# Norms and loads of a two-layer mixer network: start reordered, a layer-norm pair from unbiased tiles, reciprocals moved ahead of attention

**Trace summary.** The page is one execution under the profiler, slowest core; times in us unless marked ns, Lnnn a source line. Parts: engine busy times, 40 slices in busy tenths (PEclk is TensorE's granted clock), DMA queues, the critical chain, the costliest instruction groups (busy, mean ns, idle before and its releaser), DMA issues.

```text
span 2868.5 us, 37586 instructions
## 1 busy us (share of the span) xinstructions
PE 2682.8 (94%) x15602; PEld 2128.4 (74%) x15602; DVE 1548.2 (54%) x2252; ACT 1028.1 (36%) x1529; POOL 18.3 (1%) x38
## 2 busy tenths in 40 slices
PE   7999799979999999999999999999997888999997
PEld 4655475568888777787888887888875587788886
DVE  6785828585334554634742446424465766553344
ACT  3344434443223354224422334322345432432222
POOL 0100000000000000000000000000000000000000
PEclk9999899999999999899999999999999899899999
DMA  7811121123232231112223232233222100232322
GB/s 304 293 52 45 44 96 52 44 73 95 90 110 76 86 95 45 31 35 69 81 86 112 88 96 89 85 107 96 82 95 66 52 4 3 60 109 85 114 77 71
DMA packets 71304, 243.31 MB, mean 85 GB/s; under 512 B 7904, under 2 KB 8160, under 8 KB 70112
## 3 DMA queue, kind: packets, MB, share of 16 engines
q1 hardware_dynamic: 66240, 222.04, 24.4%
q0 software_dynamic: 4896, 18.88, 1.8%
HBM read 238.79 MB, written 2.10 MB: 84 GB/s over the span
## 4 chain that ended last, share of the span: by engine, by line
PE 84%; DVE 9%; ACT 4%; issue 2%; DMA 1%; DVEq 0%; ACTq 0%
PE bank L398 83%; DVE weights_low L2090 1%; ACT work L1446 1%; DMA work<-w_ada 1%; DVE work L2073 1%; ACT weights_high L1516 1%; DVE work L2254 1%; PE bank L603 1%; DVE residual L2073 1%; DVE rstd L2080 0%; DVE work L2144 0%; ACT normed L1446 0%; ACT silu_gate L1446 0%; DVE softmax_stats L2321 0%; DVE work L2288 0%
## 5 line engine op out<-in xcount | busy, mean ns | idle before, releaser
L398 PE MATMUL bank<-normed,weights_high 128*128 128x512 f32 x4848 | 1542.5, 399 | 44.2 <-ACT normed L1446 38.7
L398 PEld LDWEIGHTS bank<-normed,weights_high 128*128 128x128 f32 x4848 | 914.9, 191 | 277.0 <-issue 83.5
L398 PE MATMUL bank<-normed,weights_low 128*128 128x512 f32 x2424 | 957.9, 395 | 0.0
L2090 DVE TENSOR_TENSOR weights_low<-ring,weights_high 128x1024 fp32r<-128x1024 f32 (+2 forms) x431 | 483.6, 1125 | 507.7 <-ACT weights_high L1516 504.4
L1516 ACT ACTIVATE weights_high<-ring 128x1024 fp32r<-128x1024 f32 (+2 forms) x431 | 420.7, 979 | 904.8 <-PE bank L398 904.3
L398 PEld LDWEIGHTS bank<-normed,weights_low 128*128 128x128 f32 x2424 | 463.4, 191 | 98.3
L398 PE MATMUL bank<-hidden,weights_high 128*128 128x512 f32 x1408 | 433.7, 389 | 0.0
L398 PEld LDWEIGHTS bank<-hidden,weights_high 128*128 128x128 f32 x1408 | 264.3, 188 | 54.9
L2465 DVE TENSOR_TENSOR silu_gate<-bank,rstd 128x512 f32<-128x512 f32 x176 | 120.7, 690 | 329.2 <-PE bank L398 329.2
L398 PE MATMUL bank<-hidden,weights_low 128*128 128x512 f32 x704 | 273.9, 389 | 0.0
L398 PE MATMUL bank<-work 64*64 64x64 f32 (+6 forms) x1600 | 146.1, 315 | 7.3 <-ACT work L1446 3.5
(11 more groups left out here) (259 smaller groups left out, 1849.1 us busy)
## 6 DMA issues: line engine op xcount, KB each, us to landing
ring<-w_k SPq DMA_DIRECT2D x303, 512.0 KB, 3.5
ring<-w_d SPq DMA_DIRECT2D x64, 384.0 KB, 3.0
ring<-w_d SPq DMA_DIRECT2D x64, 320.0 KB, 2.9
work<-w_ada POOLq DMA_DIRECT2D x32, 512.0 KB, 5.5
work<-w_shift SPq DMA_DIRECT2D x4, 1024.0 KB, 14.2
work<-w_ada SPq DMA_DIRECT2D x7, 512.0 KB, 18.8
constants<-cst_in SPq DMA_DIRECT2D x1, 2112.0 KB, 19.6
residual<-x_in SPq DMA_DIRECT2D x4, 512.0 KB, 6.9
```

The costliest lines, as they stand in the source:

```text
L398: return pe.matmul(o, lhsT, rhs, start=start, stop=stop, skip_group_check=True)
L2090: ve.tensor_tensor(WL[:, u % SPLIT, 0:w], RING[:, u % SLOTS, 0:w], WH[:, u % SPLIT, 0:w].bitcast(F32), ALU.subtract).then_inc(unit_split, 1)
```

**Starting point.**

- median of 3 runs: 2875.97 us (2873.81 to 2876.95)
- the profiled execution: 2870.33 us, span 2868.5 us, granted TensorE clock 0.967
- TensorE matmul busy: 2682.8 us (94%)
- VectorE busy: 1548.2 us (54%)
- ScalarE busy: 1028.1 us (36%)
- DMA: 243.31 MB, mean 85 GB/s, 304 and 293 GB/s in the first two of 40 slices
- chain that ended last: PE 84%, DVE 9%, ACT 4%, issue 2%, DMA 1%

**Task.**

```python
for l in range(DEPTH):                       # DEPTH = 2
    shift, scale, gate = split(c @ w_ada[l] + b_ada[l])
    h = layer_norm(x, LN_EPS) * (1 + scale) + shift
    gq, gk, gv, ... = split(h @ w_in[l])     # 22 units of 128 features here
    q = rope(rms_norm(q, q_gain[l])); k = rope(rms_norm(k, k_gain[l]))
    # attention, short convolution, Fourier mix, each gated; y = concat @ w_out[l]
    x = layer_norm(ALPHA * x + (1 + gate) * y, LN_EPS) * ln_g[l] + ln_b[l]
```

**Modification.**

- Start: transfers of the first weight units are interleaved with those of `w_shift`; `lru_lambda` (small vectors of the second block) leaves the head of VectorE's queue for a later feed-forward stage; PE takes the first quarter of the shift rows before the sums of squares; ScalarE loads the square-root table first; VectorE's reciprocal stands after one weight split, not three.
- Gate chunks of the second layer (8 of 32) are loaded and reduced in the second layer's projection, one for each unit, and no longer in the first layer's, which now has three for each unit, not four.
- Heads: each of the five key and query tiles gets a whole root and a reciprocal of its own while the units 8 to 12 run; before, four shared one, were spread by a `pick` matmul, and the fifth had its own. The half turn of the rotation is a matmul with a permutation, not a shuffle on VectorE, and all rotations now stand ahead of the attention steps.
- Layer-norm pair: squares and sums of the second norm are taken from tiles without the bias `ln_b` (its offset from its mean goes in as the square's bias); ScalarE adds the bias later, behind the normed tiles. Two of the eight squares are summed by PE. Subtractions of the mean are dealt among the scalings, and two weight splits move behind.

The diff, cut:

```diff
@@ -360,10 +361,10 @@
-            for u in range(LEAD):
-                load(u, "k", u)
...
                 sp.dma_start(BIG[:, 32 + 4 * i:36 + 4 * i, :], w_shift[:, 4 * i:4 * i + 4, :]).then_inc(shift_in[i], 16)
+                if i < LEAD:
+                    load(i, "k", i)
@@ -383,13 +384,27 @@
             pool.wait_ge(w_loaded[SLOTS - 1], 16)
-            for m in range(4 * KT):
-                pool.wait_ge(*dve_done("ada", 1 + (m - 4) // KT, (m - 4) % KT) if m >= 4 else dve_done("ada", 0, m))
-                pool.dma_start(ada_chunk(m), w_ada[1 + m // KT][:, 2 * (m % KT):2 * (m % KT) + 2, :]).then_inc(ada_in[m % 4], 16)
-            for l in range(DEPTH):
+            def modulation_loads(a, b):
+                for m in range(a, b):
+                    if m < 4:
+                        pool.wait_ge(*dve_done("ada", 0, m))
+                    elif m == GATE1:
+                        pool.wait_ge(*dve_done("res", 0, KT - 1))
+                        pool.dma_start(BIG[:, 22:24, :], c_in).then_inc(c_again_in, 16)
+                    elif m < GATE1 or m >= GATE1 + 4:
+                        pool.wait_ge(*dve_done("ada", 1 + (m - 4) // KT, (m - 4) % KT))
+                    pool.dma_start(ada_chunk(m), w_ada[1 + m // KT][:, 2 * (m % KT):2 * (m % KT) + 2, :]).then_inc(ada_in[m % 4], 16)
+            def dft_load(l):
...
                 pool.dma_start(BIG[:, 32:36, :], dft_in).then_inc(dft_in_s, 16)
+            modulation_loads(0, GATE1)
+            dft_load(0)
+            modulation_loads(GATE1, 4 * KT)
+            dft_load(1)
@@ -493,15 +508,25 @@
-            def layer_norm(norm, after):
+            def layer_norm(norm):
...
                     step(mm(PS[6][:], cst("onesD"), tile(0)), "mean", norm)
+                    shift_rows(0)
...
                 elif norm[0] == "ln":
-                    mean_over_features(norm, "mean", lambda k: X[:, k, :], PS[6], after)
+                    for k in range(KT):
+                        pe.wait_ge(*dve_done("xn", ("pln", 0), k))
+                        ins = mm(PS[0][:], cst("onesD"), X[:, k, :], start=(k == 0), stop=(k == KT - 1))
+                        if k == KT - 1:
+                            step(ins, "mean", norm)
+                        if k in (6, 7):
+                            pe.wait_ge(*act_done("sq", norm, k - 1))
+                            mm(PS[7][:], cst("onesD"), tile(k - 1), start=(k == 6), stop=False)
                     pe.wait_ge(*dve_done("qsum", norm))
-                    step(mm(PS[7][:], cst("onesD"), tile(0)), "ms", norm)
+                    mm(PS[7][:], cst("onesD"), tile(0), start=False, stop=False)
+                    pe.wait_ge(*act_done("sq", norm, KT - 1))
+                    step(mm(PS[7][:], cst("onesD"), tile(KT - 1), start=False), "ms", norm)
@@ -534,8 +559,6 @@
                             pe.wait_ge(tile_copied, c0 + j - 3)
-                        elif j >= FILLING:
-                            pe.wait_ge(*dve_done("rn", l, 3))
@@ -543,19 +566,13 @@
                     pe.wait_ge(*act_done("rsq", l, i))
-                    if i < 4:
-                        ins = mm(PS[6][32 * i:32 * i + 32, :], cst("blk64")[:, 32:96:2], tile(17 + i))
-                    else:
-                        ins = mm(PS[7][:], cst("blk64"), tile(17 + i))
-                    step(ins, "rms", l, i)
-                def pick(i):
-                    if i < 2:
-                        pe.wait_ge(*dve_done("roots", l))
-                        pe.wait_ge(*act_done("rsd", l, 4))
-                    else:
-                        pe.wait_ge(*dve_done("rn", l, i - 2))
-                    step(mm(PS[6 + i % 2][:], cst("pick")[:, col(i)], tile(17)), "pick", l, i)
+                    step(mm(PS[6][:], cst("blk64"), tile(17 + i)), "rms", l, i)
+                def rot(i):
+                    pe.wait_ge(*dve_done("rn", l, i))
+                    if i:
+                        pe.wait_ge(*dve_done("rotated", l, i - 1))
+                    step(mm(PS[7][:], cst("perm"), tile(ROPED[i])), "rot", l, i)
@@ -569,9 +586,8 @@
                     part(j, 4, KT)
-                    if j in (V0, V0 + 1):
-                        pick(2 * (j - V0))
-                        pick(2 * (j - V0) + 1)
+                    if j - K0 >= 3:
+                        rot(j - K0 - 3)
@@ -1417,15 +1433,15 @@
             pe.wait_ge(start_in, 16)
-            step(mm(PS[5][:, 0:KT], cst("onesD"), VEC[:, VCOL["lnb"]:VCOL["lnb"] + KT]), "lnb")
+            mm(PS[5][:, 0:KT], cst("onesD"), VEC[:, VCOL["lnb"]:VCOL["lnb"] + KT]).then_inc(*pe_signal("lnb"))
             for l in range(DEPTH):
-                layer_norm(("ln", l), lambda k: act_done("x", l - 1, k))
+                layer_norm(("ln", l))
                 if l == 0:
-                    for i in range(4):
+                    for i in range(1, 4):
...
                 first_block(l)
-                layer_norm(("pln", l), None)
+                layer_norm(("pln", l))
@@ -1468,7 +1484,6 @@
                     a(tile(k), tile(8 + k), ACT.Square, "sq", norm, k, chain=False)
-                root(norm)
@@ -1488,21 +1503,18 @@
-                act.wait_ge(*dve_done("xn", ("pln", l), k))
+                act.wait_ge(*dve_done("xc2", ("ln", l + 1), k))
...
                 norm = ("ln", l)
+                act.wait_ge(*dve_done("lnb"))
                 for k in range(KT):
-                    biased(l - 1, k)
-                    if k:
-                        act.wait_ge(*act_done("x", l - 1, k - 1))
-                        a(tile(k - 1), X[:, k - 1, :], ACT.Square, "sq", norm, k - 1, bias=SHIFT[:, 0:1], chain=False)
-                act.wait_ge(*act_done("x", l - 1, KT - 1))
-                a(tile(KT - 1), X[:, KT - 1, :], ACT.Square, "sq", norm, KT - 1, bias=SHIFT[:, 0:1], chain=False)
+                    act.wait_ge(*dve_done("xn", ("pln", l - 1), k))
+                    a(tile(k), X[:, k, :], ACT.Square, "sq", norm, k, bias=SHIFT[:, 2 + k:3 + k], chain=False)
                 act.wait_ge(*pe_done("mean", norm))
-                a(tile(18), PS[6][:], ACT.Square, "off", norm, bias=SHIFT[:, 0:1], chain=False)
+                a(tile(18), PS[0][:], ACT.Square, "off", norm, chain=False)
@@ -1586,14 +1598,12 @@
                 for j in range(K0, FILLING):
-                    if j == V0 - 1:
-                        act.wait_ge(*pe_done("rms", l, 3))
-                        a(tile(17), PS[6][:], ACT.Sqrt, "rsd", l, 0, bias=v("eps6"), chain=False)
+                    evict(j, ACT.Copy)
+                    if j < V0:
+                        i = j - K0
+                        act.wait_ge(*pe_done("rms", l, i))
+                        a(tile(17 + i), PS[6][:], ACT.Sqrt, "rsd", l, i, bias=v("eps6"), chain=False)
                     elif j == V0:
-                        act.wait_ge(*pe_done("rms", l, 4))
-                        a(tile(21), PS[7][:], ACT.Sqrt, "rsd", l, 4, bias=v("eps6"), chain=False)
-                    evict(j, ACT.Copy)
-                    if j == V0:
@@ -2022,8 +2032,11 @@
                 else:
+                    root_table()
                     squares(("ln", l))
-                    for u in range(LEAD):
+                    high(0)
+                    root(("ln", l))
+                    for u in range(1, LEAD):
@@ -2032,6 +2045,8 @@
                     a(H[:, k, :], tile(8 + k), ACT.Identity, "t", f"first{l}", k, bias=MOD[:, l, k:k + 1], chain=False)
+                    if l:
+                        biased(l - 1, k)
@@ -2100,8 +2115,9 @@
                 dve.wait_ge(*pe_done("lnb"))
-                d(ve.reduce_sum(SHIFT[:, 1:2], PS[5][:, 0:KT], AX_X))
-                d(ve.tensor_scalar(SHIFT[:, 0:1], SHIFT[:, 1:2], -1.0 / KT, None, ALU.mult), "lnb", chain=False)
+                d(ve.reduce_sum(SHIFT[:, 0:1], PS[5][:, 0:KT], AX_X))
+                d(ve.tensor_scalar(SHIFT[:, 2:2 + KT], VEC[:, VCOL["lnb"]:VCOL["lnb"] + KT], SHIFT[:, 0:1], None, ALU.subtract),
+                  "lnb", chain=False)
@@ -2127,9 +2143,10 @@
                     d(ve.tensor_tensor(tile(8 + k), X[:, k, :], PS[6][:], ALU.subtract), "xc", norm, k, chain=False)
-                for u in range(LEAD):
+                low(0)
+                reciprocal_std(norm)
+                for u in range(1, LEAD):
                     low(u)
-                reciprocal_std(norm)
@@ -2140,25 +2157,26 @@
-                def centred(k):
-                    d(ve.tensor_tensor(tile(8 + k), X[:, k, :], PS[6][:], ALU.subtract), chain=(k == KT - 1))
...
                 d(ve.tensor_tensor(tile(19), PS[6][:], tile(18), ALU.subtract), "off", norm, chain=False)
-                low(UNIT0[f"firstout{l}"] + 6 + SPLIT)
-                centred(0)
+                residual_centred(l, 0)
...
                 d(ve.tensor_tensor(tile(19), PS[7][:], tile(19), ALU.subtract), "var", norm, chain=False)
-                for k in range(1, 3):
-                    centred(k)
+                if l == DEPTH - 1:
```

(108 more changed lines are left out.)

**After the run.** The kernel now needs 1.1% less time.

| | before | changed |
|---|---|---|
| median of 4 runs | 2874.89 us (2873.41 to 2876.95) | 2843.19 us (2840.11 to 2848.17) |
| ratio, 95% interval | | 0.9891 [0.9874, 0.9908] |
| profiled execution: span, granted TensorE clock | 2868.5 us, 0.967 | 2840.8 us, 0.969 |

The account below looks back on a forecast made before the run. TensorE was taken to bound the kernel, with its idle time in the first block as what can be won. Terms 4 + 5 + 10 + 4 + 1 = 24 us took 2876 to 2852 us, between 2842 and 2864 us.

Parts of the forecast that it names:

- the start: Kernel start: x some 3 us sooner, shift rows earlier, two weight splits off the reciprocal's way; 5 us, limited by scale-chunk transfers.
- the chunks: First layer's projection: 5.5 us of TensorE idle; moving a quarter of the modulation chunks to the second layer gains 4 us.
- the heads: First attention steps, both layers: fifth reciprocal and three rotations done before; 5.5 us less 0.5 us, twice 5 us.
- the layer-norm pair: Layer-norm pair: two splits moved and three sums of squares (0.69 us each) off VectorE's chain; 4 us gained.
- the last norm: Last norm of the first block: about 1 us gained, as its VectorE work is only reordered.
- strongest risk: Each layer: five reciprocals, scalings and rotations ahead of weight splits stall TensorE some 15 us; 2882 us; chance of slower 0.03.

**Why the prediction was right, and where its sum was off.**

The forecast was 24 us faster, 2852 us, within 2842 to 2864 us; measured were 31.7 us and 2843.19 us. The direction held, and the time lies 1.2 us inside the low end of the range. The first block, where all five terms act (the start, the chunks, the heads, the layer-norm pair and the last norm), gained 33.4 us by the traces; the terms sum to 24 us. Three were too small, one was too large and one was met.

**The main cause.** VectorE's queue in the first block held TensorE up in two places: in the first layer's projection weight splits stood behind modulation chunks, for whose transfers VectorE waited 9.2 us there, and ahead of the attention a head's reciprocal stood before the first row maximum. With the eight gate chunks put back into the first layer alone, the kernel took 2856.96 us, 13.8 us more than the changed kernel; with the heads put back alone, 2853.75 us, 10.6 us more. The two lean on each other, so these costs do not add up: moved ahead, the five head norms queue behind the chunks, and TensorE waited 3.9 us for them in the first layer even with three chunks to a unit. With four it waited 6.0 us for a head and 5.4 us for weight splits.

**The chunks: forecast 4 us, measured 9.3 us.** The forecast took TensorE's idle time in that stage, 5.5 us, as the most there was to win. With the heads as before and all else changed, the stretch from first product to first scores took 100.39 us, not 109.72 us. The failed step is the reading of idle time as the worth of the stage. The same 407 matmul instructions kept TensorE busy for 103.94 us before, at a granted clock of 0.94, and for 100.09 us then, at 0.97: 3.85 us had been lost as busy time, and the idle time fell by 5.5 us, from 5.78 to 0.30 us. In the chunks' own stage 224 matmuls took 56.5 us at 0.94 before and 255 took 60.3 us at 1.00 then, 0.252 and 0.236 us each. No run moved the chunks without the changed start, so what that gave this stretch is not told apart.

**The heads: forecast 10 us, 5 us in each layer; measured 4.3 us in the first and 10.4 us in the second.** These are what the projection and the first attention steps took more with the heads put back. The step that failed is the same: 6.9 us of idle time were read, but the stretch from the first scores to the seventh row maximum shrank by 8.6 us in each layer, from 42.2 to 33.6 us; in the second, 6.9 us of that had been idle and 1.7 us slower matmuls (35.28 us busy at a clock of 0.96, then 33.55 us at 1.00). VectorE paced the stretch, 37.3 us busy before and 27.2 us after, and a slower matmul only fills the gap: in the two layers before and in the second layer with the heads put back, TensorE was busy for 35.54, 35.28 and 36.84 us, at clocks of 0.96, 0.96 and 0.92, and the stretch took 42.2 us each time. The Trainium skill, Perfetto Trace Analysis, section Identifying the Most-Contended Engine, says that matmul busy time is no good measure of how close a kernel is to its limit, since pipelined instructions look smaller in the trace; the trace agrees with the advice, though what misled here was the clock. The second layer's projection gave 1.8 us more; part of that is its start, where 27 matmuls ran in the first 8 us at a clock of 0.74, against 23 at 0.62 before, and what set that clock is open.

The forecast also took the rotations' move as part of the gain. With the rotations put back on VectorE, and the reciprocals left ahead, the kernel took 2840.21 us, the same within the intervals: the second layer's attention steps took 4.2 us more and its projection 3.8 us less. Against the run with the heads put back, that leaves in the second layer 4.5 us of attention steps, where a reciprocal of 3.35 us no longer stands at the door, and 5.5 us of projection, where TensorE makes four matmuls fewer, those that spread the shared root (398 instructions, not 406). At the 0.43 us of such an instruction in the shift rows, eight of them are some 3.4 us, an estimate. So the reciprocals and the spreading matmuls were what mattered; the rotation matmuls took the place of the latter on TensorE, and no run parts the two. In the first layer 4.3 us of the 8.6 us went back, as the projection took 104.71 us and not 100.39 us, 3.9 us of it the wait behind the chunks. The forecast named that stall as its strongest risk, in both layers; it came in the first only, where the chunks fill VectorE, and in the second TensorE had no idle time in the projection (98.68 us busy of 98.68 us).

**The start: forecast 5 us, measured 2.2 us.** It was assumed that x is at hand 3 us before VectorE began to add it. The first tiles were (the first addition came at 6.75 us, not 8.73 us), but the last additions waited for their transfer until 11.36 us, and the sum ended 1.0 us sooner (the mean's matmul at 12.84 us, not 13.83 us). Even that was spent: a quarter of the shift rows, 4.78 us of TensorE, now stood ahead of the sums of squares, and the root behind those began at 26.71 us, not 26.81 us. The gain came from the reciprocal, which began at 27.43 us and not at 31.89 us, as two of three weight splits moved behind it and the other was made in time in which VectorE had waited; with the two splits done, the first scale chunk was multiplied at 33.10 us and not at 35.27 us. The other reason given, that the transfers of the scale chunks hold the start back, falls too: VectorE took them back to back. With the shift rows all behind the sums, the first product came at 44.15 us, not 44.80 us. TensorE's sums and shift rows, 22.6 us in a row there, are a second path of about the same length, and the shift columns that follow them kept VectorE waiting for 0.67 us. The 2.2 us are one trace against one: in four traces with the changed start the first product came between 44.12 and 46.49 us, the latest where x landed 1.4 us later.

**The layer-norm pair: forecast 4 us, measured 4.0 us.** The terms were two splits moved and three sums of squares fewer in VectorE's chain; no run took them one by one. From the first matmul of the pair to the first product of the second layer it took 31.28 us, not 35.20 us, so 3.9 us of the gain lie in the pair itself.

**The last norm: forecast 1 us, measured 3.2 us.** The first product of the second block comes 3.2 us sooner, all of it in the norm: 14.10 us, not 17.35 us, from the norm's first matmul. The forecast took VectorE's work as only reordered; counted from that matmul its low parts do end only 0.85 us sooner. But the first product does not need the last of them, and three subtractions of the mean and a weight split that had stood ahead of it now stand behind it. TensorE did not wait for the rest: its first matmuls ran in part at the lower clock level, slowly enough for VectorE to keep up (a mean granted clock of 0.79 in the first 7.1 us before, 0.71 in the first 7.5 us after, busy throughout).

**What came off.** The second block took longer by 5.7 us in the two profiles, and by 1.7 us in the medians if the first block gained the same there. Its stretch of 366 equal matmuls took 63.7 us at a clock of 0.92, not 60.5 us at 0.97, with the same idle time. What set the clock there is open.

**What to carry to other kernels.**

Where another engine paces a stage, size it by that engine's work and by the same matmuls at full clock, not by TensorE's idle time: matmuls at a lower granted clock fill the gap and look like work. Long vector instructions that an in-order queue holds at the door of a serial stage belong into the matmul stage ahead of it, but only where that queue has room; making the room (moving reductions to a later, slack stage) and filling it are one change and are to be costed together. Before an engine's start is moved forward, look when the last of its transfers lands, not the first.

**What the runs showed that was not expected.**

- A half turn of 32 partitions as a matmul with a permutation costs TensorE about as much as the shuffle costs the attention: without the five of them the second layer's projection took 3.8 us less, and with the shuffles its attention steps 4.2 us more. The kernel with shuffles is as fast, so this part of the change can be left out.
- The shift rows and sums, plain fp32 matmuls of 128x512, take 0.43 us an instruction at a granted clock of 1.00 (32 in 13.89 us), while the products with fp32r weights start 0.23 us apart at the same clock.
- Eight chunks of 512 KB, transferred and reduced in the second layer's projection, cost it nothing that can be seen (98.68 us with them, 99.34 us without), while in the first layer, where the head norms queue behind them, they cost 13.8 us of the whole.
